# Later loads of W_in, eight key tiles first, and moved idle products in the front of a hybrid decoder layer

## The edit

The first group of W_in (the keys' columns) is no longer loaded at the start, but once the fourth early piece of W_ada has landed; the second (the values' columns) is issued at item U3 instead of item A0, the third and fourth at U12 and U18 instead of U6 and U14. SyncE issues the row tiles 4 and on only when the first group of W_in has landed. The first eight units are keys of tiles 0 to 7, the next eight values of the same tiles, and from then on keys and values take turns as they did. Items N4 to N7 stand one each ahead of U1 to U4, and both halves of the second group's transposes stand ahead of U4. The twelve idle products behind the second half of the first transposes are gone; ten are issued behind the third piece of W_ada.

```diff
-    units = [(gname, i) for pair in (("mk", "mv"), ("mq", "fv"), ("fk", "fq")) for i in range(NT) for gname in pair]
+    units = ([("mk", i) for i in range(8)] + [("mv", i) for i in range(8)]
+             + [(gname, i) for i in range(8, NT) for gname in ("mk", "mv")]
+             + [(gname, i) for pair in (("mq", "fv"), ("fk", "fq")) for i in range(NT) for gname in pair])
...
-    BEFORE = {2: [("N", 4)], 3: [("N", 5), ("N", 6)], 4: [("N", 7), ("T", 1, 0)], 5: [("T", 1, 1)],
-              6: [("N", 8)], 8: [("N", 9)], 10: [("N", 10)], 11: [("N", 11)], 12: [("T", 2, 0)], 13: [("T", 2, 1)],
+    BEFORE = {1: [("N", 4)], 2: [("N", 5)], 3: [("N", 6)], 4: [("N", 7), ("T", 1, 0), ("T", 1, 1)],
+              8: [("N", 8)], 9: [("N", 9)], 10: [("N", 10)], 11: [("N", 11)], 12: [("T", 2, 0)], 13: [("T", 2, 1)],
...
         for i in range(4, NT):
+            if i == 4:
+                e.wait_ge(wch_in[0], 16)
...
-        e.dma_start(out=wch[0], in_=win_v[:, 0]).then_inc(wch_in[0], 16)
         e.memset(ident_f, 1.0).then_inc(k_pool, 1)
...
                 elif it[1] == 0:
-                    e.wait_ge(ada_in[2], 16)
-                    e.dma_start(out=wch[1], in_=win_v[:, 1]).then_inc(wch_in[1], 16)
+                    e.wait_ge(ada_in[3], 16)
+                    e.dma_start(out=wch[0], in_=win_v[:, 0]).then_inc(wch_in[0], 16)
...
-                if n == 6:
+                if n == 3:
+                    e.dma_start(out=wch[1], in_=win_v[:, 1]).then_inc(wch_in[1], 16)
+                elif n == 12:
                     e.dma_start(out=wch[2], in_=win_v[:, 2]).then_inc(wch_in[2], 16)
                     e.dma_start(out=wfl, in_=wfl_v).then_inc(wfl_in, 16)
-                elif n == 14:
+                elif n == 18:
                     e.dma_start(out=wch[3], in_=win_v[:, 3]).then_inc(wch_in[3], 16)
...
                 ada(EARLY[pi][0], wada_b[pi % 2], pi).then_inc(ada_ps, 1)
+                if pi == 2:
+                    e.wait_ge(mod_sb, 1)
+                    for w in range(10):
+                        mm(pbank(0), scbc3[:, 0, :], scbc[:, 0:512], True, True)
...
-                if f_ == 1:
-                    for w in range(12):
-                        mm(pbank(0), scbc3[:, 0, :], scbc[:, 0:512], True, True)
```

## The computation

```python
def hybrid_layer(x, c, w_ada, b_ada, g_mix, w_in, ...):
    mod = (jax.nn.silu(c) @ w_ada + b_ada)[:, None, :]
    sh1, sc1, gt1, sh2, sc2, gt2 = jnp.split(mod, 6, axis=-1)
    hn = rms_norm(x, g_mix) * (1.0 + sc1) + sh1
    proj = hn @ w_in                     # 1024 -> 3080 columns
    mq, mk, mv, fq, fk, fv, f_logit = jnp.split(proj, offs, axis=-1)
    mq = partial_rope(rms_norm(mq, moba_q_gain), positions)
    mk = partial_rope(rms_norm(mk, moba_k_gain), positions)
    fq, fk = rms_norm(fq, fox_q_gain), rms_norm(fk, fox_k_gain)
    log_f = jax.nn.log_sigmoid(f_logit + b_forget)
    o = concat(moba_attention(mq, mk, mv), forgetting_attention(fq, fk, fv, log_f))
    x = x + gt1 * (o @ w_out)
    ...                                  # norm, up-projection, conv, SwiGLU, down-projection
```

## Where the time went without the edit

| what | value |
|---|---|
| time, median of 3 | 1099.3 us (1099.28 to 1102.51) |
| profiled execution | 1099.7 us, span of its slowest core (core 6) 1098.1 us |
| spans of the 8 cores | 1087.8 to 1098.1 us, granted TensorE clock 0.972 to 0.984 |
| TensorE busy | 1014.7 us, 92% of the span |
| VectorE, ScalarE, GpSimd busy | 622.2, 577.1, 243.4 us |
| DMA over the first 200 us | 31.05 MB, mean 155 GB/s |
| TensorE busy in 0 to 60 us and in 60 to 110 us | 18.6 us and 44.8 us |

### One profiled run, no edit

How to read it: one execution, slowest core, us unless ns; L and a number is a source line. 1 busy time by engine, 2 the same in 40 slices (tenths; PEclk the granted TensorE clock), 3 DMA queues, 4 the chain that set the end, 5 groups by cost and what they waited for, 6 DMA issues and landing times.

```text
span 1098.1 us, 21686 instructions; the slowest of 8 cores (1087.8 to 1098.1 us)
## 1 busy us (share of the span) xinstructions
PE 1014.7 (92%) x7648; PEld 546.4 (50%) x7648; DVE 622.2 (57%) x952; ACT 577.1 (53%) x778; POOL 243.4 (22%) x288
## 2 busy tenths in 40 slices
PE   0489999989899999999899979999999999999998
PEld 0445555434567666666544534444444444444443
DVE  1457434677453323323143549995698649875985
ACT  3367343444799999999636544440244204421430
POOL 1124456523000000340000013431133202320330
PEclk9899999999899999999689989999999999999999
DMA  8955437302011110477500013421043203320315
GB/s 239 289 149 151 78 70 125 67 12 39 1 22 22 21 16 17 108 168 161 154 2 1 1 43 93 96 39 20 21 115 58 39 1 77 78 39 1 77 72 235
DMA packets 34936, 82.74 MB, mean 75 GB/s; under 512 B 19472, under 2 KB 19472, under 8 KB 32400
## 3 DMA queue, kind: packets, MB, share of 16 engines
q1 hardware_dynamic: 29504, 55.13, 16.8%
q0 software_dynamic: 5328, 26.23, 14.7%
HBM read 94.99 MB, written 8.39 MB: 94 GB/s over the span
## 4 chain that ended last, share of the span: by engine, by line
PE 78%; DVE 9%; issue 5%; DMA 4%; ACT 3%; SPq 0%; DVEq 0%; ACTq 0%
PE psum L582 66%; PE psum L751 7%; DVE arena L1184 4%; DMA arena<-w_ada 4%; DVE arena L938 3%; PE psum L605 2%; PE psum L626 1%; PE psum L790 1%; ACT arena L914 1%; ACT arena L838 1%; DVE arena L1143 1%; ACT arena L865 1%; DVE arena L1015 0%; PE psum L693 0%; ACT arena L897 0%
## 5 line engine op out<-in xcount | busy, mean ns | idle before, releaser
L582 PE MATMUL psum<-arena 128*128 128x512 bf16 (+9 forms) x4640 | 904.3, 345 | 63.4 <-DVE arena L987 41.4
L582 PEld LDWEIGHTS psum<-arena 128*128 128x128 bf16 (+3 forms) x4640 | 391.7, 99 | 468.1 <-issue 95.5
L897 ACT ACTIVATE arena<-psum 128x1024 bf16<-128x1024 f32 x272 | 252.8, 1082 | 11.2 <-PE psum L582 10.2
L1184 DVE SCALAR_TENSOR_TENSOR arena<-psum,arena 128x1023 f32<-128x1023 f32 (+1 forms) x176 | 224.5, 1280 | 44.5 <-ACT arena L930 34.1
L938 DVE TENSOR_TENSOR arena<-psum,arena 128x1024 f32<-128x1024 f32 (+7 forms) x253 | 174.0, 703 | 128.1 <-PE psum L582 111.3
L576 POOL TENSOR_TENSOR arena<-arena 128x1024 bf16<-128x1024 f32 x44 | 107.9, 2452 | 466.7 <-ACT arena L900 256.2
L930 ACT ACTIVATE arena<-psum,arena 128x1024 f32<-128x1024 f32 x88 | 105.7, 1201 | 78.5 <-PE psum L582 60.7
L751 PEld LDWEIGHTS psum<-arena 128*128 128x128 bf16 x2176 | 100.0, 100 | 52.7 <-issue 19.2
L751 PE MATMUL psum<-arena 128*128 128x65 bf16 x2176 | 113.9, 196 | 7.4 <-DVE arena L938 6.1
L929 ACT ACTIVATE arena<-psum 128x2 f32<-128x2 f32 x44 | 7.5, 171 | 190.6 <-PE psum L582 185.4
L1143 DVE RECIPROCAL arena<-psum 128x4 f32<-128x4 f32 x64 | 11.7, 182 | 150.7 <-PE psum L751 150.6
(11 more groups left out here) (88 smaller groups left out, 388.5 us busy)
## 6 DMA issues: line engine op xcount, KB each, us to landing
arena<-x SPq DMA_DIRECT2D x32, 512.0 KB, 15.0
arena<-w_up POOLq DMA_DIRECT2D x22, 512.0 KB, 5.2
arena<-w_down SPq DMA_DIRECT2D x22, 512.0 KB, 3.7
arena<-w_ada SPq DMA_DIRECT2D x4, 2048.0 KB, 31.4
arena<-w_ada POOLq DMA_DIRECT2D x8, 1024.0 KB, 9.9
out<-arena SPq DMA_DIRECT2D x16, 512.0 KB, 2.7
arena<-w_in POOLq DMA_DIRECT2D x6, 1024.0 KB, 11.1
arena<-w_out SPq DMA_DIRECT2D x8, 512.0 KB, 4.1
```

The costliest lines, as they stand in the source:

```text
L582: return e.matmul(out, lhsT=lhsT, rhs=rhs, start=start, stop=stop)
L897: e.activation(out=pt[n % NPT], in_=psum[:, ((n + 2) % 3) * 1024:((n + 2) % 3) * 1024 + 1024], func=AF.Exp).then_inc(p_sb, 1)
L1184: return e.scalar_tensor_tensor(out=cbuf[:, c_lo:c_hi], in0=src, scalar=cw[:, q_, ch:ch + 1], in1=cbuf[:, c_lo:c_hi], op0=ALU.mult, op1=AL ...
```

## On the chip

The kernel needs nearly the same time, 0.28% more.

The changed kernel is slower. Over 22 runs each, the ratio to the kernel before is 1.0028 with a 95% interval of 1.0015 to 1.0040, about 3 us on 1099.3 us; the median is 1104.1 us (1100.5 us over the 22 runs of the kernel before). The plain medians also hold executions in which one die ran at a lower clock; the ratios leave those out, and a profile of such an execution is read on its other die alone. The profiled execution shown here has a span of 1102.0 us on its slowest core, core 5.

The account below looks back on a forecast made before the run. The prediction took the front to be bound first by the DMA queues, with TensorE then nearly without a gap, so front changes carry to the end. 6.5 us less 3 us gave 3.5 us less: 1095.8 us, range 1090.5 to 1100.5 us.

Parts of the forecast that it names:

- W_ada 8 us sooner: DMA queues in the front: without W_in's first group and part of its second ahead, W_ada lands 8 us earlier, near 38 us.
- The first unit 8 us sooner, near 46.5 us: TensorE's front: W_in's first group lands near 46.5 us, so the first unit starts some 8 us before the earlier 55 us.
- The second transposes at 57 to 63 us: TensorE's front: tile 7 there between 54 and 60 us, about 3 us of scaling work, transposes at 57 to 63, before 66.5.
- Two us for the wait on the eviction and 1 us for VectorE: At unit 4: about 2 us waiting for evicted transposes; four key units in a row load VectorE, an estimated 1 us.
- 6.5 us gained less 3 us lost: Whole front, carried to the end: 6.5 us less 3 us, so 3.5 us less time expected.
- strongest way to a slower end: Tiles 4 to 7 at 62 us, TensorE idles, clock falls, units 4 to 7 cost 7 us more: 1103 us; slower 0.10.

## Review

### Why the prediction was wrong

The change makes row tiles 4 to 7 late, and that is the main cause of the 3 us that it loses. SyncE is held and asks for them only when W_in's first group is in, at 49.1 us (mean over cores), and then W_in's second group, issued 5.7 us before them on core 5, is on the same DMA engines. ScalarE squares tile 4 at 58.6 us; TensorE idles 9.5 us (mean over cores, 4.0 us before) until the second group of transposes, and the third group begins 4.9 us later than before. With the hold of tiles 4 and on taken out alone, it begins 4.5 us sooner, at parity with the kernel before (86.1 and 85.8 us). With the hold kept and W_in's second group sent behind tile 7, it begins at 85.5 us. In the measured time the latter had a ratio to the kernel before of 1.0004 [0.9987, 1.0022] against the change's 1.0028 [1.0015, 1.0040], and the former 1.0015 [0.9995, 1.0035]; both intervals hold 1, but they overlap the change's own. The shift of the front is shown clearly, its return in the total time only as far as that.

W_ada 8 us sooner: about right, 7.0 us by the end of its fourth product (mean over cores).

The first unit 8 us sooner, near 46.5 us: too much. It began at 49.6 us, some 5.5 us sooner. The prediction gave W_in's first group 8.5 us from W_ada's landing; on core 5 it took 10.5 us from its issue (8.3 to 11.0 us over the cores), and was issued 0.6 us after W_ada had landed. The trace has the DMA engines idle in between. This is the DMA view of 36 to 76 us of that core in slices of 1 us (tenths of busy share, then GB/s):

```profile
DMA  9500000998999999999789899999989961000000
GB/s 311 229 16 0 0 0 0 131 229 131 188 213 164 131 147 147 156 156 172 111 172 262 307 397 356 373 336 352 340 279 328 393 274 70 0 0 16 0 0 0
```

From 38 to 43 us almost nothing moves. A load that starts only when another has landed leaves its start-up bare, while the old first load of W_in, issued at 1.6 us, had landed by 17.5 us, long before its first use near 55 us.

The second transposes at 57 to 63 us: this is the step that failed; they began at 68.3 us. The prediction had tiles 4 to 7 asked for at 46.5 us, gave their transfer beside W_in's second group 6.4 to 13 us, and added 3 us for square, root and scaling. Measured, as means over the cores, they were asked for at 49.1 us, tile 7 was there 14.2 us later, at 63.3 us, and the transposes began 5.0 us after that. Against the middle of the forecast the three terms were short by 2.6, 4.5 and 2.0 us. In the last one, square, root and scaling took 3.5 us, near the forecast; but tile 7's square began only at 64.8 us, behind the squares of tiles 4 to 6 and of three units, which go through ScalarE one behind the other in the order of the list, and tile 4's, the first of them, began at 58.6 us.

The transfer was the largest of the three. In the slices above some 150 GB/s move from 50 to 56 us, much as before tile 4 was asked for, and 300 GB/s and more only from 58 us on. The first row below is the changed kernel on core 5 from 50.5 to 55 us, right behind the issue of tile 4 at 50.49 us; the other two are the kernel without the hold on core 1 from 51 to 57 us. q0 is GpSimd's queue with W_in's groups, q1 SyncE's with the tiles; then come packets, MB and the share of the engines' time (a packet counts whole where it begins, so a share can pass 100%):

```profile
q0 software_dynamic: 86, 0.70, 105.8%
...
q0 software_dynamic: 95, 0.75, 74.1%
q1 hardware_dynamic: 97, 0.40, 24.2%
```

In the first window no packet of x moved at all. On the eight cores tile 4's first packet came 4.1 to 4.6 us after its issue, against 0.9 to 2.6 us with the second group held back, when tile 4 was squared at 53.4 us. In the second window the two queues moved about as many packets each, but GpSimd's took three times the engines' time. The Trainium skill says that each DMA engine takes turns between the queues that have work, packet by packet (DMA: Bandwidth & Descriptors, Queues, rings and completion order). The nearly equal counts of 51 to 57 us agree with it, if the profile's packets are the page's; the 4.5 us without a packet of x are not explained by it, and no run here shows their reason.

Two us for the wait on the eviction and 1 us for VectorE: the sum came out right, 2.7 us more between the second and the third transposes (22.4 against 19.7 us), but by luck, for its parts were not. The wait on the eviction is 1.2 us, ahead of the third transposes TensorE stands 1.2 us instead of 0.5 us, and behind the long idle time the two halves of the transposes take 5.7 us instead of 5.1 us, on the lower level of the clock, 1.2 GHz, for part of them. With the old loads the order costs about 1 us by the third transposes; with the new ones, and with the idle products moved, 2.8 us (87.9 us with the loads moved alone, 90.7 us with the whole change).

So the sum was 6.5 us gained less 3 us lost; the trace gives 2.1 us lost at the second transposes and 2.7 us behind them. The prediction's strongest way to a slower end (tiles 4 to 7 only at 62 us, ten us of idle time, a fallen clock, 1103 us) named the right mechanism, but slower was given one chance in ten. That its time lies so near the measured 1104.1 us is in part luck: it took 7 us for units 4 to 7 at half speed, but they ran at full speed (64 matmuls in 14.34 us, 14.33 us with the old loads in the new order); the lower clock held for the transposes ahead of them, 0.55 of full speed on core 5 from 69.2 to 75 us.

That no gain is left even with tiles in time has its own reason, and it was not in the prediction. With the hold out, tile 4 is squared at 47.0 us but tile 5 at 57.6 us, for in ScalarE's list it stands behind the square of the first unit. The first unit waits for W_in's first group, which now moves behind and beside tiles 4 to 7, and begins at 53.7 us. This is read from the traces; no run moved tile 5's square ahead of the first unit's. Keeping the clock up for these units with 24 more idle products, which did so on five of the eight cores, left the third transposes at 85.8 us; putting the idle products of the change back where they were left them at 91.1 us (90.7 us with the change). Neither is where the time went.

Of the 4.9 us at the third transposes 3.7 us are left at the start of the attention's transposes, and 3 us of the time. What gives the rest back was not isolated. The time is that of the slowest of eight cores, whose granted clock differs by core and run (0.970 to 0.981 in the profiled execution), and a shift of 1 us is not read from it.

### What to carry to other kernels

A load that moves off a busy queue does not vanish. Look up what it meets where it now stands, and who waits behind it; here the weights' 7 us were paid by the row tiles that were held for them. A link that starts only when the last one has landed bears its start-up in full (5 us of idle DMA engines on the core shown here), and a list that all engines walk in one order makes the first late item hold even the work whose data is there. Where a tail of noise hides 3 us of 1100, compare a landmark in the front, core by core, for each variant.

### What the runs showed of the hardware

A tile of x of 512 KB landed 9.1 us after its issue beside a casting load of GpSimd's queue that had been issued 5.7 us ahead of it, and 5.3 us sooner (by the start of its square, mean over cores) when that load was held back. With that load in flight the tile's first packet moved 4.1 to 4.6 us after the issue on all eight cores, with the load held back 0.9 to 2.6 us. Where both queues moved packets (51 to 57 us on core 1 of the kernel whose tiles 4 and on are not held), they moved 95 and 97, in 74.1% and 24.2% of the engines' time. GpSimd's load of W_in, issued into idle DMA engines at 39.95 us, moved its first bytes near 43 us and landed after 10.5 us; over the eight cores the first bytes came 1.8 to 3.3 us after the issue and the landing after 8.3 to 11.0 us.
